# Two transformer blocks in split fp32: GpSimd's subtraction of the low weight parts in four column quarters

### What is the reference?

```python
def first_block(x, mem, positions, ...):
    h = rmsnorm(x, g_mix[l])
    proj = h @ w_in[l]
    ...
    merged = jax.nn.sigmoid(gl_a) * y_a + jax.nn.sigmoid(gl_b) * y_b
    x = x + merged @ w_out[l]
    ...
    hf = rmsnorm(x, g_ff[l])
    x = x + jnp.square(jax.nn.relu(hf @ w_ff1[l])) @ w_ff2[l]
    return rmsnorm(x, g_final)

def _swiglu(h, w_gate, w_up, w_down):
    return (jax.nn.silu(h @ w_gate) * (h @ w_up)) @ w_down
```

### What does the change do?

GpSimd makes each of its low parts with four subtractions, each over a quarter of the columns, instead of one over all of them. The semaphore that tells of the low part is raised by the last of the four. VectorE's low parts stay one instruction each, and nothing else is touched.

```diff
                 if kind == "G" and not by_vector(what["g"]):
 
                     wait(pool, hi_ready, what["g"] + 1, turn.g)
-                    rest(nc.gpsimd, what["g"]).then_inc(lo_ready[what["g"] % RING], 1)
+                    s, w = what["g"] % RING, groups[what["g"]]["width"]
+                    for i in range(4):
+                        v = slice(i * w // 4, (i + 1) * w // 4)
+                        ins = nc.gpsimd.tensor_tensor(wlo[:, s, v], raw[:, s, v], whi[:, s, v].bitcast(F32), ALU.subtract)
+                    ins.then_inc(lo_ready[s], 1)
                 elif kind == "distances":
                     distances(what["part"])
```

### What does the profiler show before the change?

The page is one execution under the profiler, slowest core; times in us unless marked ns, Lnnn a source line. Parts: engine busy times, 40 slices in busy tenths (PEclk is TensorE's granted clock), DMA queues, the critical chain, the costliest instruction groups (busy, mean ns, idle before and its releaser), DMA issues.

```text
span 2740.5 us, 33167 instructions
## 1 busy us (share of the span) xinstructions
PE 2668.7 (97%) x12280; PEld 2209.5 (81%) x12280; DVE 1483.6 (54%) x2177; ACT 1071.1 (39%) x1269; POOL 1155.6 (42%) x517
## 2 busy tenths in 40 slices
PE   8999999999999999999999888999999999999999
PEld 7977888888878888888888767877788888888887
DVE  7558763456675434443445876888653333333333
ACT  4333344434343333333333333333344344433442
POOL 4443334444434444444444554323344444444443
PEclk9999999999999999999999998999999999999999
DMA  6655557555545556555555455444466666666664
GB/s 216 180 158 160 151 163 226 179 195 173 181 142 192 187 184 196 188 187 191 191 187 195 156 158 150 127 123 123 139 192 191 185 184 191 197 192 190 186 191 161
DMA packets 262079, 483.60 MB, mean 176 GB/s; under 512 B 17706, under 2 KB 38372, under 8 KB 261604
## 3 DMA queue, kind: packets, MB, share of 16 engines
q1 hardware_dynamic: 261956, 482.37, 56.2%
q10 hardware_dynamic: 32, 0.01, 0.0%
HBM read 480.22 MB, written 2.10 MB: 176 GB/s over the span
## 4 chain that ended last, share of the span: by engine, by line
PE 86%; DVE 11%; issue 1%; DMA 1%; ACT 1%; DVEq 0%; SPq 0%; ACTq 0%
PE bank L907 27%; PE bank L909 27%; PE bank L908 27%; PE bank L975 2%; DVE w_split L632 2%; PE bank L938 1%; DVE scratch L1078 1%; PE bank L1006 1%; DVE s_sb L1313 1%; DVE small L1045 0%; PE bank L991 0%; DVE stage L1135 0%; DVE small L1311 0%; DVE small L1043 0%; DMA w_raw<-in_cmp_w_v 0%
## 5 line engine op out<-in xcount | busy, mean ns | idle before, releaser
L632 POOL TENSOR_TENSOR w_split<-w_raw,w_split 128x1024 fp32r<-128x1024 f32 (+2 forms) x474 | 1145.3, 2417 | 1568.1 <-ACT w_split L790 1567.9
L790 ACT ACTIVATE w_split<-w_raw 128x1024 fp32r<-128x1024 f32 (+2 forms) x920 | 958.8, 1046 | 1378.6 <-PE bank L909 1305.2
L907 PE MATMUL bank<-w_split,act_a_hi 128*128 128x512 f32 (+2 forms) x2400 | 950.6, 396 | 16.7 <-DVE w_split L632 11.4
L909 PE MATMUL bank<-w_split,act_a_lo 128*128 128x512 f32 (+2 forms) x2400 | 928.7, 387 | 0.0
L908 PE MATMUL bank<-w_split,act_a_hi 128*128 128x512 f32 (+2 forms) x2400 | 927.8, 387 | 0.0
L632 DVE TENSOR_TENSOR w_split<-w_raw,w_split 128x1024 fp32r<-128x1024 f32 (+2 forms) x446 | 653.3, 1470 | 378.7 <-ACT w_split L790 378.0
L907 PEld LDWEIGHTS bank<-w_split,act_a_hi 128*128 128x128 f32 x2400 | 455.1, 190 | 106.2 <-DVE w_split L632 11.9
L909 PEld LDWEIGHTS bank<-w_split,act_a_lo 128*128 128x128 f32 x2400 | 454.0, 189 | 89.8
L908 PEld LDWEIGHTS bank<-w_split,act_a_hi 128*128 128x128 f32 x2400 | 455.4, 190 | 83.0
L907 PE MATMUL bank<-w_split,act_b_hi 128*128 128x512 f32 x1248 | 491.5, 394 | 3.2 <-issue 2.9
L909 PE MATMUL bank<-w_split,act_b_lo 128*128 128x512 f32 x1248 | 487.1, 390 | 0.0
(11 more groups left out here) (182 smaller groups left out, 1086.8 us busy)
## 6 DMA issues: line engine op xcount, KB each, us to landing
w_raw<-in_w_ff SPq DMA_DIRECT2D x256, 512.0 KB, 4.0
w_raw<-in_w_in SPq DMA_DIRECT2D x208, 512.0 KB, 3.7
w_raw<-in_w_gate SPq DMA_DIRECT2D x88, 512.0 KB, 4.2
w_raw<-in_w_up SPq DMA_DIRECT2D x88, 512.0 KB, 3.9
w_raw<-in_w_down SPq DMA_DIRECT2D x88, 512.0 KB, 4.2
w_raw<-in_w_out SPq DMA_DIRECT2D x64, 512.0 KB, 4.0
w_raw<-in_w_in SPq DMA_DIRECT2D x24, 368.0 KB, 3.6
w_raw<-in_w_dsa_o SPq DMA_DIRECT2D x16, 512.0 KB, 4.0
```

The costliest lines, as they stand in the source:

```text
L632: return engine.tensor_tensor(wlo[:, s, 0:w], raw[:, s, 0:w], whi[:, s, 0:w].bitcast(F32), ALU.subtract)
L790: nc.scalar.activation(whi[:, s, 0:w], raw[:, s, 0:w], ACT.Copy).then_inc(hi_ready, 1)
L907: pe.matmul(o, hi[:, cols], rhs_hi, start=k == 0, stop=False)
L909: ins = pe.matmul(o, lo[:, cols], rhs_hi, start=False, stop=k == c["kt"] - 1)
```

### How long did it take before?

| | |
|---|---|
| median of 3 runs | 2743.53 us (2742.51 to 2747.97) |
| span of the profiled execution | 2740.5 us |
| TensorE (PE) busy | 2668.7 us, 97% |
| its weight loads (PEld) busy | 2209.5 us, 81% |
| VectorE (DVE) busy | 1483.6 us, 54% |
| GpSimd (POOL) busy | 1155.6 us, 42% |
| ScalarE (ACT) busy | 1071.1 us, 39% |
| HBM traffic | 176 GB/s over the span |

### What was predicted before the run?

The prediction took TensorE, busy for nearly the whole span, to set the end, with nearly all of VectorE's gain off the path. 2743.5 us less 5 gave 2738 us, between 2722 and 2752.

### Did it help?

Change in run time: -0.85%.

With the quarters the kernel takes 2719.39 us (2717.35 to 2720.73, 4 runs) against 2743.02 us (2739.81 to 2747.97, 4 runs): ratio 0.9915, 95% interval 0.9901 to 0.9929, or 23.6 us less.

The account below looks back on a forecast made before the run.

Parts of the forecast that it names:

- what VectorE's low parts get back: Over 446 low parts VectorE loses about 0.25 us each, 112 us; about three quarters, 80 us, expected back.
- the step from VectorE's time to TensorE's: Some 40 us of TensorE's waits hang on VectorE; 13% of that, 5 us, comes off the time.
- the feared side: Where VectorE's work is dense, GpSimd's part ends 4 us later, TensorE or a load waits: about 2756 us; slower 0.21.
- the ring: GpSimd parts end perhaps 0.3 to 1 us later, but the ring runs three groups, some 9 us, ahead.

Follow-up runs that it names:

- halves: Every GpSimd low part made in two subtractions of half the columns, against the kernel before with whole subtractions: 2725.44 us (ratio 0.9936).

### Why the direction was right and the gain four times too small

**The cause.** GpSimd's subtraction reads SBUF, and VectorE instructions with two SBUF inputs, and some with one, sit it out to its end: a product over 2 columns took up to 2.15 us instead of 0.16, and a one-input step over 4 columns 2.39 us instead of 0.17. As quarters it lets VectorE in sooner. In the mixers, where TensorE waits for chains of VectorE's work, those chains end sooner and TensorE with them: of the 22.0 us that the profiled span lost, 20.2 lie there (the first 431 us, which hold most of the first block's mixer, and the second block's mixer from 1453 to 1988 us). Quarters outside the feed-forward loops alone took 2717.6 us, the whole gain; inside them alone 2742.0 us, none. With GpSimd's low parts filled, all but 4 of their columns, by a memset, which reads nothing, VectorE's low part averaged 1.21 us instead of 1.47 and the kernel took 2673.0 us. With a second memset, which held GpSimd nearly as long as a subtraction (2.1 of 2.4 us), it took 2684.3 us.

The Trainium skill, page "SBUF — State Buffer", section "Who interferes with whom", states that a VectorE instruction with two SBUF inputs contends with a GpSimd instruction that reads SBUF, not with one that only writes it. Its section "SBUF: two separate sides" adds that of two such instructions the one that starts first holds the shared ports for its whole length and the other is blocked. The traces agree: VectorE's longest low part was 3.42 us beside GpSimd's subtractions and 1.27 us with one memset in their place (with two, a single one of 446 took 1.63 us).

**Right: what VectorE's low parts get back.** The forecast put their loss at 112 us and expected 80 back. Their busy time fell from 653.3 to 572.3 us, by 81. A quarter took 0.80 us on average, where 0.6 had been estimated.

**Wrong: the step from VectorE's time to TensorE's.** The forecast took some 40 us of TensorE's waits to hang on VectorE and gave back 13% of that, about VectorE's own rate of gain: 5 us. Measured were 23.6. The 40 us were near the mark: TensorE's waits that name VectorE add up to 47.2 us. But they fell by 14.2 us, 30%, and in the first mixer by 5.6 of 6.7 us. A wait is what is left when TensorE's work is taken from the length of VectorE's chain. When the chain gets 1 us shorter, the wait can get up to 1 us shorter, whatever its own length. In the mixers VectorE's busy time fell by 52.8 us and the time by 20.2; elsewhere it fell by 56.8 us and the time by 1.8. So VectorE's gain where TensorE waits for it is an upper bound, of which 38% arrived here; no wait can give back more than itself. That such chains were long could be read ahead: the chain that ended last gave VectorE 11% of the span, some 300 us, and after the change 6%. In the second mixer 12.0 of the 14.6 us are TensorE's idle time (47.7 to 35.7 us), 5.6 of them one wait for which the profile shows no releaser and whose cause stays open; the other 2.6 are in its busy time for the same work, with the mean granted clock at 0.96 of full speed instead of 0.95.

**Left out: VectorE's other work.** The forecast counted low parts alone. Of the 109.5 us that VectorE won, 28.5 lie in other instructions, and 18.6 of these in the second mixer, where low parts won only 5.7. Two of its lines there, a tiny product in the softmax and the squares of the head norms (min/median/max in ns); before, each:

```profile
L1311 DVE TENSOR_TENSOR small<-small x24: 161/164/2151, 1716.6 to 1881.2; 128x2 f32<-128x2 f32 x24
```

```profile
L1078 DVE TENSOR_TENSOR scratch<-stage x16: 419/2021/2895, 1560.6 to 1890.4; 128x512 f32<-128x512 f32 x12, 128x256 f32<-128x256 f32 x4
```

With the quarters:

```profile
L1315 DVE TENSOR_TENSOR small<-small x24: 160/164/745, 1705.4 to 1859.9; 128x2 f32<-128x2 f32 x24
```

```profile
L1082 DVE TENSOR_TENSOR scratch<-stage x16: 414/1068/1240, 1551.9 to 1868.3; 128x512 f32<-128x512 f32 x12, 128x256 f32<-128x256 f32 x4
```

The product over 2 columns in the softmax's chain took up to 2.15 us before and 0.75 at most with quarters. The minimum shows what an instruction costs, the maximum what it sat out.

**Right: the feared side stayed small.** GpSimd's low part ends later (2.83 us undisturbed, 3.82 with VectorE between, 2.39 before), but TensorE's waits on GpSimd grew only from 3.8 to 4.9 us. The forecast's reason, that the ring runs far enough ahead, fits this.

**What quarters don't give back.** Take VectorE's 1259 us, measured with one memset in place of each subtraction, as its time with little disturbance (one-input work is still lengthened beside memsets, as the last section shows). Then it lost 224 us to GpSimd with whole subtractions, 154 with halves and 115 with quarters. Of its low parts' loss 70% is back (653.3 to 572.3, floor 537.7), of all the rest only 26% (108.8 to 80.3). One reason shows in a chain of tiny instructions, the reciprocal square root of a head norm by Newton steps, while GpSimd makes three low parts in a row. Before (start, length in us):

```profile
1605.62 1.80 DVE L1039 TENSOR_SCALAR small<-small 128x4 f32<-128x4 f32 x1
...
1607.66 2.39 DVE L1041 TENSOR_SCALAR small<-newton_i 128x4 int32<-128x4 int32 x1
1610.09 0.16 DVE L1043 TENSOR_TENSOR small<-small 128x4 f32<-128x4 f32 x1
...
1610.49 2.24 DVE L1045 SCALAR_TENSOR_TENSOR small<-small 128x4 f32<-128x4 f32 x1
...
1613.95 0.69 DVE L1083 TENSOR_TENSOR stage<-stage,small 128x512 f32<-128x512 f32 x1
```

With the quarters:

```profile
1597.18 0.17 DVE L1043 TENSOR_SCALAR small<-small 128x4 f32<-128x4 f32 x1
1597.38 0.63 DVE L1044 TENSOR_SCALAR newton_i<-small 128x4 int32<-128x4 int32 x1
...
1598.74 0.65 DVE L1047 TENSOR_TENSOR small<-small 128x4 f32<-128x4 f32 x1
...
1604.23 0.65 DVE L1049 SCALAR_TENSOR_TENSOR small<-small 128x4 f32<-128x4 f32 x1
1604.91 0.69 DVE L1087 TENSOR_TENSOR stage<-stage,small 128x512 f32<-128x512 f32 x1
```

Before, three of the steps sat out what was left of a subtraction each, two of them with one SBUF input; after, eleven of them take some 0.65 us in place of 0.17, about the length of a quarter each. The chain from its first step to the final product takes 8.33 us before (1605.62 to 1613.95) and 7.73 after. Shorter pieces hardly helped this row of tiny instructions, since each of them meets a piece; the long and single ones above gained more. Pieces finer than a quarter were not tried.

### What carries over to other kernels?

A long GpSimd instruction that reads SBUF can put its whole length into a VectorE instruction with two SBUF inputs, and into some with one; cut it, or move that work away from stretches in which TensorE waits for VectorE. To price such a change, take stretch by stretch what VectorE wins and count it where TensorE waits for VectorE, at most one for one (here 20.2 of 52.8 us) and at most the wait itself, and nothing where TensorE is busy throughout; a share of the total wait says little. A tiny instruction whose maximum lies far above its minimum (2.15 against 0.16 us) shows what it sat out.

### What did the runs show of the hardware?

- A write-only GpSimd instruction is no neutral neighbour. With GpSimd's subtractions replaced by memsets, all but 4 columns, the two-input tiny product took 162 ns on average with one memset and with two. The one-input softmax scaling of 128x128 went from a mean of 349 to 512 ns when a second memset of 0.94 us was added; it had taken 557 ns beside whole subtractions and 448 beside quarters. The same section of the Trainium skill's page "SBUF — State Buffer" states that `tensor_scalar` can enter a mode in which it contends with GpSimd when its operands meet the mode's conditions. These rows fit that; no run shows which mode this line runs in.
- Splitting a 1024-column subtraction on GpSimd in four cost 0.44 us (2.39 to 2.83 us undisturbed), some 0.15 us for each further instruction.
